# Sixteen of the 22 down blocks by seven block products instead of eight

### Which function is being tuned?

```python
def _swiglu(x, w_gu, w_down):
    g, u = jnp.split(x @ w_gu, 2, axis=-1)
    return (jax.nn.silu(g) * u) @ w_down
...
        x = _layer_norm(ALPHA * x + y, ln_g[l, 0], ln_b[l, 0])
        x = _layer_norm(ALPHA * x + _swiglu(x, ffn_w_gu[l], ffn_w_down[l]), ln_g[l, 1], ln_b[l, 1])
```

### Which lines change?

The first 16 of the 22 blocks of z are taken in two slices of eight (K = 8 blocks, in 2 x 2 halves), each with four pairs of output blocks (`v` = 0 to 7): seven products of 24 matmuls of 258 columns for a pair, in place of eight. The halves of z are called b11, b12, b21, b22 (first index by row blocks, second by columns), their sums t1 to t4; both are formed and split anew for each slice, in the memory of xh, xl, th and tl. Products of a shared bank pair are copied (slice 0, ScalarE) or added (slice 1, VectorE) to x32 as they come. x32 is overwritten by this, so x is stored to HBM before the pairs and read back for four residual sums in the second slice. The other three groups stay plain: one by itself, then the last stage of two groups as before. Left out of the diff are semaphore counts, addresses, and the bodies of helpers that load, sum or split one named piece.

```diff
 LAST = FG - 1
-FFN_COUNTS = {"down": LAST * KB * NCH, "sum": LAST * KB * NCH, "res": KB}
+LATE = 2
+FFN_COUNTS = {"down": LATE * KB * NCH, "sum": LATE * KB * NCH, "res": KB // 2}
...
+NS2 = 2
+NJ = KB // 2
+ND = NS2 * NJ
...
+LOW_ORDER = (M_N1K1, M_N1K2, M_S1, M_S3, M_N2K2, M_S2, M_S4)
...
+                def down_weights(v, dst):
+                    sl2, j = v // NJ, v % NJ
+                    for m in range(2):
+                        sp.dma_start(dst[m].rearrange("p (k n) -> p k n", k=KB),
+                                     w_dn[l][:, 8 * sl2:8 * sl2 + 8, (2 * j + m) * P:(2 * j + m + 1) * P]).then_inc(p["a"], 16)
+                def spare_weights(v):
+                    u = NP + v
+                    if v == 1:
+                        sp.wait_ge(*p.at("formed", down_formed(0)))
+                    else:
+                        sp.wait_ge(*p.at("wsum", 4 * u))
+                        sp.wait_ge(*p.at("wlow", MULTS * (u - 1) + LOW_ORDER.index(M_N2K2) + 1))
+                    if v < ND:
+                        down_weights(v, [spare_raw[m][:, :] for m in range(2)])
...
+                sp.wait_ge(*ln[2 * l].at("y", NCH * KB // 2))
+                sp.dma_start(x_t[l][0:KB:2, :, :].rearrange("k p t -> p k t"), x32[:, 0:KB:2, :]).then_inc(p["x"], 16)
+                sp.wait_ge(*p.at("plow", 1))
+                sp.dma_start(x_t[l][1:KB:2, :, :].rearrange("k p t -> p k t"), x32[:, 1:KB:2, :]).then_inc(p["x"], 16)
                 sp.wait_ge(*p.at("tsum", 4))
+                sp.wait_ge(*p.at("x", 32))
...
+                for name in ("b12", "b22"):
+                    z_second(0, name)
+                sp.wait_ge(*p.at("made", MADE * (NP - 1)))
+                down_weights(0, pair_w[0]["load"])
+                sp.wait_ge(*p.at("made", MADE * (NP - 1) + 2 * (M_N1K1 + 1)))
+                z_first(0, "b11")
+                sp.wait_ge(*p.at("made", MADE * (NP - 1) + 2 * (M_N1K2 + 1)))
+                z_first(0, "b21")
...
+                sp.wait_ge(*p.at("plow", z_low_at(0, "t3")))
+                z_second(1, "b12")
+                sp.wait_ge(*p.at("plow", z_low_at(0, "b22")))
+                z_second(1, "b22")
+                for v in range(2, NJ + 1):
+                    spare_weights(v)
+                sp.wait_ge(*p.at("made", MADE * (NP + NJ - 1) + 2 * (M_N1K1 + 1)))
+                z_first(1, "b11")
+                sp.wait_ge(*p.at("made", MADE * (NP + NJ - 1) + 2 * (M_N1K2 + 1)))
+                z_first(1, "b21")
...
-                for grp in range(2, FG - 1):
-                    sp.wait_ge(*s.at("down", (grp - 1) * KB * NCH))
-                    dst = [wraw[:, 1 + d, :] for d in range(2)] if grp % 2 else even_raw
-                    down(grp, 0, dst[0])
-                    if grp == FG - 3:
-                        sp.wait_ge(*s.at("res", KB))
-                    load_z(grp)
...
+                sp.wait_ge(*s.at("res", NJ))
+                sp.wait_ge(*p.at("made", end + 2 * (M_N1K1 + 1)))
+                late_z(FG - 3, "b11", xraw[:, 0:2, :])
+                sp.wait_ge(*p.at("zout", 16 * FG))
+                sp.wait_ge(*p.at("made", end + 2 * (M_S2 + 1)))
+                late_z(FG - 1, "b12", zraw[0][:, :, :])
+                sp.wait_ge(*p.at("made", end + 2 * (M_S1 + 1)))
+                late_z(FG - 2, "b21", zraw[1][:, :, :])
...
+                def down_lo(u, k):
+                    pool.wait_ge(*p.at("whigh", MULTS * u + k + 1))
+                    raw = pair_w[0]["raw"][k]
+                    if u > NP and k in (M_N1K1, M_N1K2, M_N2K2):
+                        raw = spare_raw[k == M_N2K2][:, (k != M_N1K1) * WQ:(k != M_N1K1) * WQ + WQ]
+                    if k == M_S1:
+                        pool.wait_ge(*p.at("wsum", 4 * u + 2))
+                    if k == M_S2 or u == NP:
+                        pool.wait_ge(*p.at("wsum", 4 * u + 4))
+                    pool.tensor_tensor(pair_w[0]["lo"][k], raw, f32(pair_hi[k][:, :]), ALU.subtract).then_inc(p["wlow"], 1)
+                def b11_lo(sl2):
+                    pool.wait_ge(*p.at("phigh", z_high_at(sl2, "b11")))
+                    pool.wait_ge(*p.at("tsum", z_sum_at(sl2, "t2")))
+                    pool.tensor_tensor(xl[:, 0:KH, 0:HALF], xraw[:, 0:KH, 0:HALF], f32(xh[:, 0:KH, 0:HALF]), ALU.subtract).then_inc(p["whole"], 1)
+                def t2_lo(sl2):
+                    pool.wait_ge(*p.at("phigh", z_high_at(sl2, "t2")))
+                    pool.wait_ge(*p.at("tsum", z_sum_at(sl2, "t4")))
+                    pool.tensor_tensor(tl[T_2][:, :, :], traw[T_2][:, :, :], f32(th[T_2][:, :, :]), ALU.subtract).then_inc(p["whole"], 1)
+                for k in (M_N1K1, M_N1K2, M_S2):
+                    down_lo(NP, k)
+                b11_lo(0)
+                down_lo(NP, M_S1)
+                t2_lo(0)
+                for k in (M_S3, M_N2K2, M_S4):
+                    down_lo(NP, k)
+                for v in range(ND - 1):
+                    for k in LOW_ORDER:
+                        if v == NJ - 1 and k == M_S1:
+                            b11_lo(1)
+                        if v == NJ - 1 and k == M_N2K2:
+                            t2_lo(1)
+                        down_lo(NP + v + 1, k)
...
+                    if turn:
+                        z_high(0, "b11")
+                        z_high(0, "b21")
+                    for k in range(M_S1):
+                        pair_high(u + 1, i + 1, 0, k)
+                    if turn:
+                        z_high(0, "t2")
+                    pair_high(u + 1, i + 1, 0, M_S1)
+                    if turn:
+                        z_high(0, "t1")
                     save_u3(u)
-                    if not last:
-                        pair_high(u + 1, i + 1, 0, M_S3)
-                def z_high(grp):
-                    k = 2 if grp == FG - 3 else grp % 2
-                    act.wait_ge(*p.at(f"z{k}", 16 if k == 2 else 16 * ((5 if grp == FG - 1 else grp // 2 + 1))))
-                    dst = xh[:, 6:8, :] if k == 2 else zh[:, 2 * k:2 * k + 2, :]
-                    act.activation(dst, zraw[k][:, :, :], ACT.Copy).then_inc(p["phigh"], 1)
-                def down_pair(grp):
-                    n = n0 + 4 + 2 * grp
-                    free_at = s.at("down", (grp - 1) * KB * NCH) if grp > 1 else p.at("made", 2 * MULTS * NP)
-                    for d in range(2):
-                        if grp % 2:
-                            if grp == 1:
-                                act.wait_ge(*p.at("formed", (GATED + FORMED) * LAST))
-                            high_of(n + d, wraw[:, 1 + d, :], whi[:, 1 + d, :], free_at)
-                        elif grp:
-                            high_of(n + d, even_raw[d][:, :], even_hi[d][:, :], free_at)
-                        else:
-                            high_of(n + d, even_raw[d][:, :], even_hi[d][:, :],
-                                    p.at("made", 2 * MULTS * (NP - 1) + d * 2 * (M_N1K2 + 1)))
-                        if d == 0 and grp > 1:
-                            z_high(grp)
+                    pair_high(u + 1, i + 1, 0, M_S3)
+                    if turn:
+                        z_high(0, "t4")
+                        z_high(0, "t3")
+                        pair_high(u + 1, i + 1, 0, M_N2K2)
+                        pair_high(u + 1, i + 1, 0, M_S4)
+                        z_high(0, "b22")
...
+                def down_pair(v):
+                    copies, nxt, turn = v < NJ, v < ND - 1, v == NJ - 1
+                    if v == 1:
+                        act.wait_ge(*p.at("formed", down_formed(0)))
+                    if v == NJ - 1:
+                        act.wait_ge(*p.at("zout", 16 * FG))
+                    if copies:
+                        copy_a(v, M_N1K1, ((0, 0),))
+                    if nxt:
+                        down_hi(v + 1, M_N1K1)
+                        down_hi(v + 1, M_N1K2)
+                    if turn:
+                        z_high(1, "b11")
+                    if copies:
+                        copy_a(v, M_S2, ((0, 1),))
+                    if turn:
+                        z_high(1, "b21")
+                        z_high(1, "t2")
+                    if nxt:
+                        down_hi(v + 1, M_S2)
+                        down_hi(v + 1, M_S1)
+                    if turn:
+                        z_high(1, "t1")
+                    if copies:
+                        copy_a(v, M_S3, ((1, 1), (1, 0)))
+                    if nxt:
+                        down_hi(v + 1, M_S3)
+                    if turn:
+                        z_high(1, "t4")
+                    if nxt:
+                        down_hi(v + 1, M_N2K2)
+                    if turn:
+                        z_high(1, "t3")
+                    if nxt:
+                        down_hi(v + 1, M_S4)
+                    if turn:
+                        z_high(1, "b22")
...
-                def rest(m):
-                    dve.wait_ge(*s.at("sum", DBANKS + NCH * (m + 1)))
```

(217 more changed lines are left out.)

270 lines of the change are left out of this document (178 added, 92 removed).

### What did one profiled run look like?

The page is one execution under the profiler, slowest core; times in us unless marked ns, Lnnn a source line. Parts: engine busy times, 40 slices in busy tenths (PEclk is TensorE's granted clock), DMA queues, the critical chain, the costliest instruction groups (busy, mean ns, idle before and its releaser), DMA issues.

```text
span 2663.8 us, 48004 instructions
## 1 busy us (share of the span) xinstructions
PE 2521.2 (95%) x17611; PEld 2454.5 (92%) x17611; DVE 1342.5 (50%) x2439; ACT 913.9 (34%) x1751; POOL 1043.6 (39%) x705
## 2 busy tenths in 40 slices
PE   8999998999999999979999899989899999999996
PEld 8999997999999999869999688879799999999995
DVE  3222258443343766655265677762763343356655
ACT  3111125333333211233222676651543333321123
POOL 2222244544444221433322666644464444422232
PEclk9999998999999999989999999989999999999998
DMA  3111111222232223105478877741122223232211
GB/s 113 47 47 47 40 49 33 83 84 63 81 93 86 105 85 113 42 8 166 152 259 305 251 194 200 204 147 40 38 69 85 79 65 93 79 111 96 99 61 64
DMA packets 215262, 271.51 MB, mean 102 GB/s; under 512 B 13959, under 2 KB 169607, under 8 KB 214140
## 3 DMA queue, kind: packets, MB, share of 16 engines
q1 hardware_dynamic: 207004, 236.90, 27.8%
q0 software_dynamic: 8160, 33.30, 4.1%
HBM read 205.68 MB, written 64.51 MB: 101 GB/s over the span
## 4 chain that ended last, share of the span: by engine, by line
PE 78%; DVE 7%; DMA 4%; POOL 3%; ACT 3%; issue 2%; SPq 2%; DVEq 0%; POOLq 0%; ACTq 0%
PE ps L2526 24%; PE ps L2527 24%; PE ps L2528 24%; PE ps L2928 1%; DMA ncb<-ccum 1%; PE ps L2913 1%; PE ps L2910 1%; PE ps L2946 1%; DVE traw L2121 1%; DVE zl L2027 1%; PE ps L2945 1%; DVE ln_t L1918 1%; DMA o_t<-oe 1%; DMA kp<-cache_k 0%; DVE x L1862 0%
## 5 line engine op out<-in xcount | busy, mean ns | idle before, releaser
L994 POOL TENSOR_TENSOR pair_lo<-pair_raw,pair_hi 128x512 fp32r<-128x512 f32 x240 | 326.0, 1381 | 430.3 <-ACT pair_hi L1357 422.3
L2526 PE MATMUL ps<-xh,whi 128*128 128x344 f32 x1320 | 432.6, 328 | 31.3 <-POOL xl L913 10.9
L871 POOL TENSOR_TENSOR wlo<-wraw,whi 128x1024 fp32r<-128x1024 f32 x91 | 219.4, 2413 | 586.6 <-ACT whi L1237 426.5
L2527 PE MATMUL ps<-xl,whi 128*128 128x344 f32 x1320 | 425.8, 323 | 0.0
L2528 PE MATMUL ps<-xh,wlo 128*128 128x344 f32 x1320 | 425.6, 322 | 0.0
L2526 PE MATMUL ps<-th,pair_hi 128*128 128x258 f32 x1280 | 362.1, 283 | 2.4 <-POOL tl L1000 1.9
L2528 PE MATMUL ps<-th,pair_lo 128*128 128x258 f32 x1280 | 362.6, 283 | 0.0
L2527 PE MATMUL ps<-tl,pair_hi 128*128 128x258 f32 x1280 | 361.8, 283 | 0.0
L2020 DVE TENSOR_TENSOR x<-x,ps 128x344 f32<-128x344 f32 x432 | 215.8, 511 | 169.6 <-PE ps L2528 169.0
L2526 PE MATMUL ps<-zh,whi 128*128 128x344 f32 x864 | 285.6, 330 | 6.8 <-DVE zl L2486 5.7
L2526 PEld LDWEIGHTS ps<-xh,whi 128*128 128x128 f32 x1320 | 251.6, 191 | 39.6 <-POOL xl L913 11.8
(11 more groups left out here) (310 smaller groups left out, 5662.7 us busy)
## 6 DMA issues: line engine op xcount, KB each, us to landing
pair_raw<-ffn_w_gu SPq DMA_DIRECT2D x80, 512.0 KB, 5.0
zraw<-z_t SPq DMA_DIRECT2D x22, 1032.0 KB, 6.0
z_t<-zout SPq DMA_DIRECT2D x20, 1032.0 KB, 6.6
kp<-cache_k SPq DMA_DIRECT2D x32, 512.0 KB, 6.1
vp<-cache_v SPq DMA_DIRECT2D x32, 512.0 KB, 5.3
wraw<-a_w_in SPq DMA_DIRECT2D x24, 512.0 KB, 3.7
even_raw<-ffn_w_down SPq DMA_DIRECT2D x20, 512.0 KB, 3.7
wraw<-ffn_w_down SPq DMA_DIRECT2D x20, 512.0 KB, 6.2
```

The costliest lines, as they stand in the source:

```text
L871: pool.tensor_tensor(lo, raw, f32(hi), ALU.subtract).then_inc(w_lo, 1)
L994: pool.tensor_tensor(pair_w[q]["lo"][k], pair_w[q]["raw"][k], f32(pair_hi[k][:, :]), ALU.subtract).then_inc(p["wlow"], 1)
L2526: pe.matmul(out, w_h, m_h, start=start, stop=False, skip_group_check=onto)
L2527: pe.matmul(out, w_h, m_l, start=False, stop=False, skip_group_check=onto)
```

### How long did it take before?

| | |
|---|---|
| time, median of 3 runs | 2665.75 us (2664.82 to 2671.86) |
| the profiled execution: its own time, and the span of its trace | 2665.48 us, 2663.8 us |
| granted TensorE clock, mean | 0.975 |
| TensorE matmul busy | 2521.2 us, 95% |
| VectorE, ScalarE, GpSimd busy | 1342.5, 913.9, 1043.6 us |
| HBM read, written | 205.68 MB, 64.51 MB |
| load of one group of z (1032 KB), issue to landing | 6.0 us median |

### What was predicted before the run?

TensorE was taken to set the down stage's time: 2665.75 us, less 40 for shorter matmuls and 12 for the entry, plus 33 for three seams a layer, gave about 2647 us, range 2630 to 2665.

### Did it help?

The edit cost 1.4% of the run time.

The changed kernel takes 2709.24 us (median of 4 runs, 2700.24 to 2713.59) against 2668.78 us: ratio 1.0145, 95% interval 1.0125 to 1.0165. It is 1.45% slower, and outside the range that was given. The profiled execution has a span of 2707.5 us.

A forecast was written before the change was run, and what follows sets the result against it.

The forecast's parts named there:

- the first and the second seam: Where each slice's operands are renewed: 7 us of idle TensorE at the first, 6 us at the second, per layer.
- the shorter matmuls: Down stage: 258-column matmuls at 0.120 us replace 344-column ones at 0.157, 20 us less a layer, 40 in all.
- the easier entry: Entry to the down stage: most short waits between groups go, about 12 us in both layers, lower clock (0.96) included.
- the third seam: From second slice to plain groups: one VectorE split follows the last sum, 3.5 us of idle TensorE a layer.
- x goes through HBM and back: Down stage: writing x out and reading it back stays behind the first products and the residual sums, at no added cost.
- one chain of splits: Seams: four sums and seven splits of z per slice, 2.30 us on VectorE, 4.9 on GpSimd; weight splits 1.3.
- removed clock dip at the old entry: Entry to the down stage: lower clock (0.96) counted with the short waits that go, together about 12 us in both layers.
- strongest contrary case: At each seam VectorE falls a whole pair behind; seams cost 30 us a layer, kernel 2674 us; slower 0.11.

### Why was the prediction wrong?

The prediction was 2647 us with a range of 2630 to 2665, faster with a chance of 0.75; the kernel took 2709.24 us. The main cause of the measured outcome is the renewal of the operands of z (loading, summing and splitting them) at the two points of each layer where a slice of eight blocks begins, the first and the second seam. With it left out at the second seam alone the kernel took 2661.36 us (47.9 us less than the changed kernel), and with it left out at both, 2628.96 us (32.4 us less again): 80.3 us in all, against the 26 us that the prediction charged for these two seams (7 + 6 us in each of two layers).

**The gain was about right.** The prediction took 40 us from the shorter matmuls (0.157 us at 344 columns, 0.120 us at 258) and 12 us from the easier entry, less 7 us for the third seam (from the second slice to the plain groups): 45 us net. With both renewals left out the kernel was 39.1 us faster than before, with 27 of 417 matmuls (3.2 us) still lost at the first seam of layer 0. The trace of the changed kernel shows 336 matmuls in 40 us between the seams, 0.119 us each, and the third seam loses under 4 us a layer, as foreseen. That x goes through HBM and back is hidden, as the prediction said: with that traffic cut to 8 of 1032 columns the kernel took 2706.96 us, with the same ratio to the kernel before.

**The seams were mis-sized, and the method was at fault.** The step that failed is the 7 us and 6 us of idle TensorE for the first and the second seam; by the count of matmuls in layer 0 they cost 17.7 and 22.9 us. With 44.6 us a layer for all three seams in place of 16.5, the prediction's own sum would give 2703 us. It followed one chain of splits through each seam, with durations read from the kernel before (2.30 us on VectorE, 4.9 and 1.3 us on GpSimd), and let VectorE and GpSimd run side by side. What the runs showed in its place:

1. *PSUM banks are drained by the same queues.* VectorE's additions to x32 and ScalarE's copies, each 0.4 us, stand in program order between sums and splits of 2 to 6 us. TensorE's longest wait in layer 0, 13.0 us, was for one such addition behind four splits of z that the product waiting for the bank did not need. With three of them moved behind the first additions, and nothing else changed, the kernel took 2699.91 us, 9.3 us less by the medians of four runs each. The first seam has the same pattern, from the trace alone: of 11.3 us of waits there 8.3 are for banks: VectorE's last gate/up products, formed late, and a ScalarE copy; 3.0 are for a split.
2. *The two engines shut each other out.* Six of GpSimd's eight splits of z at these seams took 6.6 to 6.8 us where the prediction had 4.9, a weight sum of VectorE took 5.11 us where it takes 0.69, and a weight split of GpSimd 3.3 us where it takes 1.3. With GpSimd's two long splits at the second seam given to VectorE, 4.6 us more work for the engine that looked busiest, the kernel took 2684.16 us, 15.8 us less than with VectorE's order changed alone. That this gain comes from fewer meetings of the engines is shown only in part: the weight sum fell back to 0.69 us, and the wait that it stood before fell from 6.4 to 4.3 us, but the larger fall, from 8.8 to 4.4 us, was in a wait for GpSimd, whose queue had also become shorter. The Trainium skill, "SBUF — State Buffer", section "Who interferes with whom", says that a VectorE instruction with two SBUF inputs and a GpSimd instruction that reads SBUF exclude each other, and the second to start waits for the whole of the first. The trace agrees in its times: 962.12 + 2.31 = 964.43 us is where a VectorE sum ends, the GpSimd split that started at 962.16 ends 4.5 us later at 968.91, and the 0.69 us weight sum that started at 964.35 ends at 969.46.
3. *The clock.* In the second seam of layer 0 the mean granted clock was 0.82, and in the first 0.86. Before its first product the second seam has another wait, of 6.5 us, that ends with an addition to x32. Behind it the matmuls (L2899 to L2901) run at the lower level, 0.21 us apart instead of 0.12, for about 4.4 us:

```profile
973.63 0.43 DVE x L2346
974.06 0.14 issue
974.20 0.55 PE ps L2899
974.75 0.21 PE ps L2900
974.97 0.22 PE ps L2901
...
979.52 0.12 PE ps L2901
```

   The prediction had credited a removed clock dip at the old entry and charged none at the new seams. The 22.9 us lost at the second seam are 19.7 us of idle TensorE and, by difference, 3.2 us of slow matmuls.

**The other side was named, and given too little.** The prediction's strongest contrary case was that VectorE, with sums of z and the additions that free PSUM in one order, falls behind and the seams cost 30 us a layer, with 2674 us for the kernel. That is the first of the mechanisms above; the engines shutting each other out was not in it. The first two seams alone cost 40.6 us in layer 0 by the count of matmuls, and the chance of slower was put at 0.11. The order of the new queues could be read from the diff: four splits stand ahead of `take_a`, the addition that frees the bank.

**What stays open.** Of the 47.9 us of the second seams, the order of VectorE's queue accounts for 9.3, the move of two splits from GpSimd to VectorE for 15.8 more, whichever of its two effects is the larger, and 22.8 were not taken apart. The operands of a slice can be loaded only when the products before release their place (b11 arrives 6.4 us after that at the second seam), and VectorE alone has some 20 us of sums and splits there; which of the two is the larger wasn't tried. The stages of layer 0 grew by 18.1 us and those of layer 1 by 17.8, which makes 36 us of the 40.5 us between the medians. The rest falls in unchanged parts, in the attention stage, whose length differed by some 8 us (261.6 to 269.6 us) between the traces of kernels that do not differ there; why it does was not looked into.

### What carries over to other kernels?

A scheme that saves a fixed share of matmuls pays for forming its operands at each change of operands, where TensorE has to wait for them: here 39 us of saving against 80 us at four seams. Cost such a seam engine by engine in program order, with the drains of PSUM in the list, and add the time of those operations of VectorE (two SBUF inputs) and GpSimd that would overlap, as if they were one queue. Put what frees a bank ahead of what is needed later, and try a short critical stretch on one of the two engines rather than on both, the one that is faster at it: VectorE takes 2.3 us for a split of 128x2064, GpSimd 4.6.

### What did the runs show of the hardware?

A VectorE sum of 128x512 with two SBUF inputs took 5.11 us beside a GpSimd split, and 0.69 us alone; six GpSimd splits of 128x2064 took 6.6 to 6.8 us beside VectorE's, and the two others 4.6 us. After 6.5 us without matmuls TensorE ran at the lower of its two clock levels (1.2 in place of 2.4 GHz), with matmuls of 258 columns 0.21 us apart, and went back about 4.4 us later. A matmul pair stage of 258 columns keeps 0.119 to 0.120 us a matmul where 344 columns take 0.157: 76% of the time for 75% of the columns.
